# Weight streams in HBM as rows of 4096 bytes, two rows to a partition, in place of rows of 8192

## The chip, the cores and the metric

The kernel runs as one program on all 8 cores of a Trainium2 chip. Each core has a matrix engine (PE, whose weight loads are listed as PEld), a vector engine (DVE), a scalar engine (ACT), GpSimd (POOL), the SyncE queue (SP) and 16 DMA engines that move data between HBM, the memory outside the cores, and SBUF, the memory inside, which has 128 partitions. The metric is the device time of the slowest core in microseconds. The cores compute different tokens of the same sequence with the same program and do not talk to one another.

## The reference

Two layers of an encoder trunk over 512 tokens of width 1024, in float32. In each layer there are three sub-layers: a SwiGLU feed-forward block of inner width 2816, a mixer with four branches (attention in a window, pooling, a convolution module, a short gated convolution), and a second feed-forward block. Each is normed before, and shifted, scaled and gated by vectors that come from a conditioning vector c:

```python
cond = jax.nn.silu(c)
for l in range(DEPTH):
    mod = (cond @ ada_w[l] + ada_b[l]).reshape(b, N_MOD, 1, D_MODEL)
    ...
    h = modulate(rmsnorm(x, ffn1_norm[l]), sh1, sc1)
    x = x + 0.5 * g1 * swiglu(h, ffn1_wi[l], ffn1_wo[l])
    h = modulate(rmsnorm(x, mix_norm[l]), sh2, sc2)
    y = hybrid_mixer(h, cos, sin, w_in[l], w_gate[l], ...)
    x = x + g2 * y
    h = modulate(rmsnorm(x, ffn2_norm[l]), sh3, sc3)
    x = x + 0.5 * g3 * swiglu(h, ffn2_wi[l], ffn2_wo[l])
return x
```

What matters here is the volume of weights. The matrices of the feed-forward blocks and the mixer, and ada_w with its 1024 x 9216 numbers in each layer, are about 300 MB in float32, and every core needs all of them once.

## The kernel before

Each core takes 64 tokens of the output and computes up to 192 tokens (its own and those that they look back on). The host lays the weights out beforehand in `_lay_out`. Two streams result, both in HBM:

- `stream`: the matrices of the feed-forward blocks and the mixer, cut into tiles of 128 x 128 in the order in which PE uses them, 16 tiles to a block (`BLOCK`), 215 blocks of 1 MB. PE takes a tile as the one operand of a matmul (`weigh` at L575, `halves` at L593); in some feed-forward blocks ACT and DVE first split a half block into a high part (`w_hi`, L1002) and a low part (`ring_lo`, L1313), and PE multiplies three times (L678 to L680).
- `ada`: the matrices ada_w, two outputs' worth of rows of 1024 numbers to a partition, 72 blocks of 1 MB. DVE multiplies such a row with cond and sums it (L1268), two instructions to a block.

Both streams pass through the same 13 buffers of 1 MB in SBUF (`SLOTS`), which have the names `ring`, `ring_lo` and `ada_buf` depending on what lies in them. `load_order` sorts the 287 loads by the tile at which each is wanted, `slot_plan` gives each load a slot and says which earlier block must have been used up before. The SP queue walks through this plan (L525 to L539): it waits until the block before in the slot is used (`mod_cols` counts DVE's steps, `blocks_used` counts PE's blocks), and issues the load (L533 for ada, L535 for the stream). SP does nothing beside it but the small loads of the start (L519 to L524), the three masks after one of the blocks (L538), and the three stores of the output at the end (L542). A consumer waits for the count of its slot, `slot_loaded`, and each slot has a semaphore of its own. So the loads run at most 13 blocks ahead of what is used, in one fixed order.

In a block of `stream` the host wrote, for each of 128 partitions, the 16 tiles' rows behind one another: 16 x 128 numbers, or 8192 bytes without a gap. The load is then one row of 8192 bytes to a partition. The same holds for `ada` with 2 x 1024 numbers.

Of the kernel before, what the change touches and what calls it, by code (L numbers as in the profile page):

```python
# [34 lines left out]
P = 128  # L35
LAYERS = 2
SEQ = 512
D = 1024
# [57 lines left out]
BLOCK = 16  # L96
# [9 lines left out]
BLOCKS = LAYERS * LAYER_TILES // BLOCK  # L106
# [4 lines left out]
ADA_BLOCK = 2  # L111
# [116 lines left out]
def trunk_program(nc, io):  # L228
    ctx = ExitStack()
    with ctx:  # L230
        place = [(nc.sbuf_base + 31) // 32 * 32]

        def sb(name, shape, dt=F32):
            at = place[0]
            place[0] += (4 * int(np.prod(shape[1:])) + 31) // 32 * 32
            return nc.alloc_sbuf_tensor_at(name, shape, dt, offset=at)
# [3 lines left out]
        ring = [sb(f"ring{s}", [P, BLOCK, P]) for s in range(SLOTS)]  # L240
# [3 lines left out]
        ada_buf = [sb(f"ada_buf{s}", [P, ADA_BLOCK, D]) for s in range(SLOTS)]  # L244
# [80 lines left out]
        def sig(name, per_layer=1):  # L325
            return Signal(nc, ctx, name, per_layer)
# [4 lines left out]
        slot_loaded = [sig(f"slot_loaded{s}") for s in range(SLOTS)]  # L331
# [169 lines left out]
        use((l, "act_turn", len(ROUNDS) - 1), act_copied, 0, len(ROUNDS) - 1)  # L501
        use((l, "y_turn", 1), x_updated, l, 3 * DK - 1)
        bank_of = {key: ps[n % 8] for n, (key, _, _) in enumerate(uses)}

        def par_col(l, name, i=0):
# [11 lines left out]
        @block.sync  # L517
        def _(sp):
            sp.dma_start(cond[0:1, :], io["c"]).then_inc(cond_loaded.sem, 16)  # L519
            sp.dma_start(mats[:], io["mats"]).then_inc(cond_loaded.sem, 16)  # L520
            for dst, src in ((angle_i, "positions"), (freq, "freq"), (ada_bias, "ada_bias")):
                sp.dma_start(dst[:], io[src]).then_inc(small_loaded.sem, 16)
            sp.dma_start(x[:], io["x"]).then_inc(x_loaded.sem, 16)
            sp.dma_start(par[:], io["par"]).then_inc(par_loaded.sem, 16)  # L524
            for kind, i, slot, before in PLAN:  # L525
                if before is not None:
                    was, n = before
                    if was == "ada":
                        sp.wait_ge(mod_cols.sem, ADA_BLOCK * (n + 1))
                    else:  # L530
                        sp.wait_ge(blocks_used.sem, n + 1)
                if kind == "ada":
                    sp.dma_start(ada_buf[slot][:], io["ada"][i]).then_inc(slot_loaded[slot].sem, 16)  # L533
                else:
                    sp.dma_start(ring[slot][:], io["stream"][i]).then_inc(slot_loaded[slot].sem, 16)  # L535
                    if i == MASKS_AFTER:
                        for dst, src in ((valid, "valid"), (key_mask, "key_mask"), (per_window, "per_window")):
                            sp.dma_start(dst[:], io[src]).then_inc(masks_loaded.sem, 16)  # L538
            pieces = ((0, 4), (4, 7), (7, 8))  # L539
            for a, b in pieces:  # L540
                sp.wait_ge(x_updated.sem, x_updated(LAYERS - 1, 2 * DK + b - 1))
                sp.dma_start(io["out"][:, a:b, :], x[:, a:b, T - CHUNK:]).then_inc(out_stored.sem, 16)  # L542
            sp.wait_ge(out_stored.sem, 16 * len(pieces))

        @block.tensor
        def _(pe):
# [107 lines left out]
            def split_ffn(l, f):  # L654
# [73 lines left out]
                for kk in range(FK - LATE):  # L728
                    if kk == 4:
                        turn_act(len(SPLIT_ROUNDS) - 1)  # L730
                    for r, (first, _) in enumerate(SPLIT_ROUNDS):
                        if kk == first:
                            pe.wait_ge(act_lo_ready.sem, act_lo_ready(n, 2 * r + 1))
                    for c in range(2):
                        second(kk, c)
                    used(UP_HALVES + kk)
# [196 lines left out]
            def tail_ffn(l):  # L933
                norm(l, 2)

                def turn_act(r):
                    pe.wait_ge(tail_act_ready.sem, tail_act_ready(0, r))
                    out = claim((l, "act_turn", r))
                    for i in range(ROUNDS[r][1]):
                        mm = nc.tensor.transpose(out[:, i * P:i * P + P], tail_act[r % 2][:, i * P:i * P + P], ident)  # L940
                    mm.then_inc(act_turned.sem, 1)

                for r, (_, width) in enumerate(ROUNDS):
                    for side in ("tail_gate", "tail_up"):
                        out = claim((l, side, r))
                        for kk in range(DK):
                            if (r, side) == (0, "tail_gate"):
                                pe.wait_ge(h_ready.sem, h_ready(l, DK + kk))
                            halves(out[:, 0:width * P], h[:, kk, OUT[l]:], width, kk == 0, kk == DK - 1,
                                   tail_ffn_done if kk == DK - 1 else None)  # L950
                        if r and side == "tail_gate":
                            turn_act(r - 1)
                out = claim((l, "y", 1))
                turned = 0
                for kk in range(FK):
                    if kk == 3:
                        turn_act(len(ROUNDS) - 1)
                    while turned < len(ROUNDS) and kk >= ROUNDS[turned][0]:
                        pe.wait_ge(act_copied.sem, act_copied(0, turned))
                        turned += 1  # L960
                    halves(out, act_in[:, kk, 0:CHUNK], 4, kk == 0, kk == FK - 1, y_done if kk == FK - 1 else None)
                turn_y((l, "y_turn", 1), 1)
# [749 lines left out]
def _lay_out(inputs):  # L1712
    f = {name: np.asarray(a) for name, a in inputs.items()}
# [6 lines left out]
    stream = []  # L1720
# [27 lines left out]
    for l in range(LAYERS):  # L1748
# [62 lines left out]
    i = np.arange(P)  # L1811
# [2 lines left out]
    turn[low + HD // 2, low] = -1.0  # L1814
    turn[low, low + HD // 2] = 1.0
    shared = {
        "stream": np.stack(stream).reshape(BLOCKS, BLOCK, P, P).transpose(0, 2, 1, 3),
        "ada": f["ada_w"].transpose(0, 2, 1).reshape(-1, ADA_BLOCK, P, D).transpose(0, 2, 1, 3),
        "ada_bias": f["ada_b"].reshape(-1, P).T,
        "c": f["c"].reshape(1, D),  # L1820
        "freq": np.tile((10000.0 ** (-np.arange(0, HD, 2, dtype=np.float32) / HD)).astype(np.float32), 4)[:, None],
# [39 lines left out]
```

## Time and profile before

| | |
|---|---|
| median of 3 runs | 929.17 us (926.29 to 940.01) |
| the profiled execution | 928.48 us |
| its span, slowest core (core 6) | 926.7 us |
| spans of the 8 cores | 918.4 to 926.7 us |
| PE busy | 764.9 us, 83% |
| PEld busy | 624.6 us, 67% |
| DVE busy | 535.9 us, 58% |
| ACT busy | 263.6 us, 28% |
| queue of SP's transfers | 303.16 MB, 96.9% of 16 engines' span |
| HBM read | 302.88 MB, 327 GB/s over the span |

Busy times of engines overlap and do not add up to the span. The share of a DMA queue is the time that its packets took on the 16 DMA engines over 16 times the span. A packet of a load is one row that lies without a gap on both sides. In the strip of 40 slices each digit is a share in tenths for a fortieth of the span, 23.2 us. In the waits, a line says how long the engine named first stood still until the engine or transfer named second released it. SPq is the SyncE queue that issues the DMAs.

### The profile page before, as it was taken

The page shows a single profiled execution, that of the slowest core. Times are in us where ns is not written, and L with a number is a line of the kernel's source. Part 1 is how long each engine was busy: PE and PEld are TensorE (multiplying, and loading weights), DVE is VectorE, ACT ScalarE, POOL GpSimd, SP SyncE. Part 2 cuts the span into 40 slices and gives each one's busy share as a digit, 9 for nine tenths or more (in the row PEclk, how much of TensorE's full clock was granted, in tenths as well). Part 3 has the DMA queues.
Part 4 walks back from the last instruction along what each step waited for, and adds up shares of the span by engine and source line. Part 5 has one row for each costly group of instructions (what it writes and reads, how often), then busy time and mean ns, then how long its engine had stood idle before and what let it go on. Part 6 is the DMA issues. An engine that isn't in the chain of part 4 may idle for free.

```text
span 926.7 us, 11454 instructions; the slowest of 8 cores (918.4 to 926.7 us)
## 1 busy us (share of the span) xinstructions
PE 764.9 (83%) x4575; PEld 624.6 (67%) x4575; DVE 535.9 (58%) x1119; ACT 263.6 (28%) x432; POOL 0.2 (0%) x4
## 2 busy tenths in 40 slices
PE   3198997899899697999799978999899756577665
PEld 2187887899899597999688767878799311132231
DVE  4735553443579994643798879989599452310000
ACT  2100000000111025111786768868420130030000
POOL 0000000000000000000000000000000000000000
PEclk8599999999989799999899999999999978979999
DMA  8999999999999899999999999999999969999996
GB/s 253 335 338 334 334 338 340 338 338 333 336 341 337 275 328 341 341 332 336 340 341 338 338 337 344 339 333 341 340 330 327 341 229 330 342 343 338 341 339 216
DMA packets 43750, 303.88 MB, mean 328 GB/s; under 512 B 5937, under 2 KB 6577, under 8 KB 6962
## 3 DMA queue, kind: packets, MB, share of 16 engines
q1 hardware_dynamic: 43698, 303.16, 96.9%
q8 instruction: 36, 0.59, 0.2%
q14 instruction: 16, 0.13, 0.1%
HBM read 302.88 MB, written 0.26 MB: 327 GB/s over the span
## 4 chain that ended last, share of the span: by engine, by line
DMA 47%; PE 27%; DVE 18%; ACT 4%; issue 2%; SPq 2%; DVEq 0%; ACTq 0%
DMA ring<-stream_in 44%; PE bank L575 12%; DVE ada_buf L1268 5%; PE bank L678 5%; PE bank L679 4%; PE bank L680 4%; DMA ada_buf<-ada_in 3%; DVE conv_out L1468 3%; DVE odd_taps L1468 3%; SPq L533 1%; DVE ring_lo L1313 1%; ACT w_hi L1002 1%; PE bank L593 1%; DVE q_root L1477 1%; ACT square L992 1%
## 5 line engine op out<-in xcount | busy, mean ns | idle before, releaser
L575 PE MATMUL bank<-h,ring 128*128 128x128 f32 (+2 forms) x2176 | 311.5, 304 | 49.4 <-ACT h L1020 31.2
L575 PEld LDWEIGHTS bank<-h,ring 128*128 128x128 f32 x2176 | 303.2, 197 | 60.7 <-ACT h L1020 28.3
L1268 DVE SCALAR_TENSOR_TENSOR ada_buf<-ada_buf,cond 128x1024 f32<-128x1024 f32 x144 | 171.0, 1217 | 6.3 <-DMA ada_buf<-ada_in 6.3
L1313 DVE TENSOR_TENSOR ring_lo<-ring,w_hi 128x1024 fp32r<-128x1024 f32 x132 | 154.9, 1219 | 18.0 <-ACT w_hi L1002 15.3
L1002 ACT ACTIVATE w_hi<-ring 128x1024 fp32r<-128x1024 f32 x132 | 135.2, 1058 | 49.5 <-PE bank L678 26.5
L593 PE MATMUL bank<-ring,h 128*64 128x512 f32 (+2 forms) x384 | 79.9, 557 | 37.0 <-DMA ring<-stream_in 35.1
L593 PEld LDWEIGHTS bank<-ring,h 128*64 128x64 f32 x384 | 27.0, 146 | 86.8 <-DMA ring<-stream_in 49.1
L678 PE MATMUL bank<-w_hi,h_hi 128*128 128x512 f32 x192 | 74.4, 388 | 12.4 <-DVE h_lo L1302 7.1
L680 PE MATMUL bank<-ring_lo,h_hi 128*128 128x512 f32 x192 | 73.3, 382 | 0.0
L679 PE MATMUL bank<-w_hi,h_lo 128*128 128x512 f32 x192 | 73.2, 381 | 0.0
L1342 DVE SCALAR_TENSOR_TENSOR x<-bank,mod_gate,x 128x128 f32<-128x128 f32 (+2 forms) x48 | 13.7, 334 | 92.6 <-PE bank L609 46.4
L575 PE MATMUL bank<-first_act,ring 128*128 128x192 f32 x352 | 58.0, 327 | 2.2 <-DMA ring<-stream_in 2.1
L575 PEld LDWEIGHTS bank<-first_act,ring 128*128 128x128 f32 x352 | 57.1, 190 | 3.1 <-DVE first_act L1362 1.8
L1362 DVE TENSOR_TENSOR first_act<-silu,bank 128x192 f32<-128x192 f32 x22 | 7.8, 354 | 79.1 <-ACT silu L1043 79.1
L678 PEld LDWEIGHTS bank<-w_hi,h_hi 128*128 128x128 f32 x192 | 37.2, 194 | 22.2 <-issue 9.5
L1043 ACT ACTIVATE silu<-bank 128x192 f32<-128x192 f32 x22 | 7.3, 331 | 129.0 <-PE bank L575 129.0
L680 PEld LDWEIGHTS bank<-ring_lo,h_hi 128*128 128x128 f32 x192 | 37.1, 193 | 7.0
L679 PEld LDWEIGHTS bank<-w_hi,h_lo 128*128 128x128 f32 x192 | 37.3, 194 | 6.6
L1468 DVE SCALAR_TENSOR_TENSOR conv_out<-z,par,conv_out 128x128 f32<-128x128 f32 (+1 forms) x120 | 37.2, 310 | 0.0
L1436 DVE TENSOR_TENSOR tail_act<-tail_act,bank 128x512 f32<-128x512 f32 (+2 forms) x4 | 2.1, 520 | 58.9 <-PE bank L593 58.9
L678 PE MATMUL bank<-w_hi,act_hi 128*128 128x512 f32 x88 | 34.5, 392 | 0.9 <-DVE ring_lo L1313 0.9
L1468 DVE SCALAR_TENSOR_TENSOR odd_taps<-z,par,odd_taps 128x128 f32<-128x128 f32 (+1 forms) x112 | 34.7, 310 | 0.0
(179 smaller groups left out, 641.6 us busy)
## 6 DMA issues: line engine op xcount, KB each, us to landing
ring<-stream_in SPq DMA_DIRECT2D x215, 1024.0 KB, 27.6
ada_buf<-ada_in SPq DMA_DIRECT2D x72, 1024.0 KB, 25.5
x<-x_in SPq DMA_DIRECT2D x1, 768.0 KB, 7.5
mats<-mats_in SPq DMA_DIRECT2D x1, 256.0 KB
per_window<-per_window_in SPq DMA_DIRECT2D x1, 256.0 KB, 27.1
par<-par_in SPq DMA_DIRECT2D x1, 218.0 KB, 8.2
key_mask<-key_mask_in SPq DMA_DIRECT2D x1, 128.0 KB, 25.9
out_x<-x SPq DMA_DIRECT2D x1, 128.0 KB, 2.0
```

Source lines behind the costliest of these rows:

```text
L533: sp.dma_start(ada_buf[slot][:], io["ada"][i]).then_inc(slot_loaded[slot].sem, 16)
L575: mm = nc.tensor.matmul(out, ring[slot_at(b)][:, i, :], rhs, start=start, stop=stop)
L593: mm = nc.tensor.matmul(out[CHUNK * j:CHUNK * j + CHUNK, :], tokens, ring[slot_at(b)][:, i:i + width, :].rearrange("p i m -> p (i m)"), st ...
L678: release(nc.tensor.matmul(result, a1, w1, start=first, stop=False))
L679: release(nc.tensor.matmul(result, a2, w1, start=False, stop=False))
L680: return nc.tensor.matmul(result, a1, w2, start=False, stop=last)
L992: S.activation(square[:, m, t0:], x[:, m, t0:], ACT.Square).then_inc(square_ready.sem, 1)
L1002: S.activation(w_hi[g % HI_BUFS][:], ring[slot_at(b)][:, i:i + HALF_BLOCK, :], ACT.Copy).then_inc(hi_done.sem, 1)
L1268: V.scalar_tensor_tensor(w, w, 1.0, cond[:], ALU.mult, ALU.mult, accum_out=mods[:, i:i + 1]).then_inc(mod_cols.sem, 1)
L1313: V.tensor_tensor(ring_lo[slot_at(b)][:, i:i + HALF_BLOCK, :], ring[slot_at(b)][:, i:i + HALF_BLOCK, :], w_hi[g % HI_BUFS][:].bitcast(F32) ...
L1342: V.scalar_tensor_tensor(x[:, m, t0:], y, mod_gate[:, g, m:m + 1], x[:, m, t0:], ALU.mult, ALU.add).then_inc(x_updated.sem, 1)
L1468: ins = V.scalar_tensor_tensor(sums[t % 2], src, w, sums[t % 2], ALU.mult, ALU.add)
```

## The change

In the host's layout each block now is written as two halves behind one another. The first half holds, for all 128 partitions, the first 8 tiles' rows (for ada: the first row of 1024 numbers), 4096 bytes for each partition; then comes the second half, 512 KiB further on, with the other 4096 bytes of each partition. The DMA of a block has a source pattern of 128 partitions x 2 rows x 1024 numbers and puts both rows of a partition behind one another in the slot, where the data lies exactly as before. Number, size and order of the transfers, slots, waits and all computing stay as they are.

```diff
@@ -530,9 +530,9 @@
                 if kind == "ada":
-                    sp.dma_start(ada_buf[slot][:], io["ada"][i]).then_inc(slot_loaded[slot].sem, 16)
+                    sp.dma_start(ada_buf[slot][:], io["ada"][i].rearrange("e p d -> p e d")).then_inc(slot_loaded[slot].sem, 16)
                 else:
-                    sp.dma_start(ring[slot][:], io["stream"][i]).then_inc(slot_loaded[slot].sem, 16)
+                    sp.dma_start(ring[slot][:].rearrange("p (e i) m -> p e i m", e=2), io["stream"][i].rearrange("e p i m -> p e i m")).then_inc(slot_loaded[slot].sem, 16)
@@ -1814,8 +1814,8 @@
-        "stream": np.stack(stream).reshape(BLOCKS, BLOCK, P, P).transpose(0, 2, 1, 3),
-        "ada": f["ada_w"].transpose(0, 2, 1).reshape(-1, ADA_BLOCK, P, D).transpose(0, 2, 1, 3),
+        "stream": np.stack(stream).reshape(BLOCKS, 2, BLOCK // 2, P, P).transpose(0, 1, 3, 2, 4),
+        "ada": f["ada_w"].transpose(0, 2, 1).reshape(-1, ADA_BLOCK, P, D),
```

## Rows read from the trace of the kernel before

**Rows 1.** The page, parts 2 and 3: rates in 40 slices, packets, queue.

```profile
DMA  8999999999999899999999999999999969999996
GB/s 253 335 338 334 334 338 340 338 338 333 336 341 337 275 328 341 341 332 336 340 341 338 338 337 344 339 333 341 340 330 327 341 229 330 342 343 338 341 339 216
DMA packets 43750, 303.88 MB, mean 328 GB/s; under 512 B 5937, under 2 KB 6577, under 8 KB 6962
...
q1 hardware_dynamic: 43698, 303.16, 96.9%
```

**Rows 2.** The page, part 6: issues, KB each, median us to landing.

```profile
ring<-stream_in SPq DMA_DIRECT2D x215, 1024.0 KB, 27.6
ada_buf<-ada_in SPq DMA_DIRECT2D x72, 1024.0 KB, 25.5
```

**Rows 3.** The DMA view of 400 to 700 us.

```profile
DMA packets 13905, 101.37 MB, mean 338 GB/s; under 512 B 1544, under 2 KB 1544, under 8 KB 1544
...
q1 hardware_dynamic: 13884, 101.10, 99.2%
```

**Rows 4.** Stages of core 6: us, busy by engine, PEclk, DMA share, GB/s.

```profile
100.00:150.00 50.00, 43.90 (x254) 39.39 (x252) 26.81 (x52) 4.45 (x11) 0.00 (x0) 1.00 1.00 335
350.00:400.00 50.00, 47.58 (x411) 46.96 (x412) 28.58 (x76) 16.62 (x32) 0.00 (x0) 0.97 1.00 339
550.00:600.00 50.00, 44.05 (x198) 35.91 (x197) 45.53 (x61) 40.96 (x56) 0.00 (x0) 0.97 0.99 339
800.00:850.00 50.00, 35.92 (x150) 13.54 (x150) 10.35 (x30) 8.92 (x23) 0.00 (x0) 0.90 0.99 340
```

**Rows 5.** Waits for landed data, us in total, times, longest.

```profile
PEld bank L593 <- DMA ring<-stream_in: 83.6, 39, 8.0
PE bank L593 <- DMA ring<-stream_in: 61.4, 42, 7.1
ACT w_hi L1002 <- DMA ring<-stream_in: 21.4, 13, 9.9
PE bank L575 <- DMA ring<-stream_in: 16.2, 14, 4.0
DVE ada_buf L1268 <- DMA ada_buf<-ada_in: 6.3, 7, 2.5
```

**Rows 6.** The same stages view, 750 to 760 us, cores 0, 1, 6 and 7.

```profile
750.00:760.00 10.00, 4.63 (x22) 1.30 (x20) 7.14 (x20) 1.12 (x2) 0.00 (x0) 0.97 1.02 361
750.00:760.00 10.00, 6.36 (x24) 2.01 (x22) 7.12 (x24) 0.72 (x2) 0.00 (x0) 0.84 0.73 229
750.00:760.00 10.00, 4.78 (x16) 1.45 (x14) 6.90 (x22) 0.73 (x2) 0.00 (x0) 0.73 0.74 242
750.00:760.00 10.00, 4.40 (x20) 1.30 (x20) 5.70 (x14) 1.11 (x2) 0.00 (x0) 1.00 1.02 380
```

**Rows 7.** DMA view of 235 to 237.5 us, then microseconds of the stages view.

```profile
DMA packets 179, 0.92 MB, mean 366 GB/s; under 512 B 21, under 2 KB 47, under 8 KB 78
...
q1 hardware_dynamic: 179, 0.92, 104.6%
...
234.00:235.00 1.00, 1.00 (x8) 1.00 (x7) 1.00 (x3) 0.00 (x0) 0.00 (x0) 1.00 0.91 315
236.00:237.00 1.00, 1.00 (x8) 1.00 (x8) 0.00 (x0) 0.00 (x0) 0.00 (x0) 1.00 1.14 399
```

**Rows 8.** DMA view of 8 to 10 us.

```profile
DMA packets 171, 0.47 MB, mean 237 GB/s; under 512 B 25, under 2 KB 126, under 8 KB 161
...
q1 hardware_dynamic: 171, 0.47, 91.9%
```

**Rows 9.** SP's issues: start and us in the chain; then durations and landing of L535.

```profile
4.38 1.33 SPq L533
5.74 0.74 SPq L533
...
L535 SPq DMA_DIRECT2D ring<-stream_in x215: 327/328/6733, 10.5 to 886.8; - x108
...
DMA to landing us min/median/max: 6.4/27.6/35.9
```

**Rows 10.** SP's own waits, us in total, times, longest.

```profile
SPq L535 <- DVE ada_buf L1268: 219.2, 38, 24.2
SPq L535 <- PE bank L679: 169.7, 60, 9.8
```

**Rows 11.** The stages view of core 6, 760 to 770 us.

```profile
760.00:770.00 10.00, 3.25 (x12) 0.76 (x8) 2.83 (x7) 0.38 (x1) 0.00 (x0) 0.84 1.00 313
```

## The prediction

> **What bounds the kernel now.** I read the page's share of DMA and its rates first, then the queue's own view, then the stages, then the waits. The profiled execution took 928.48 us with a span of 926.7 us on the slowest core, so 1.8 us lie around the span; the median of the runs shown is 929.17 us, 0.7 us above it. Sums below are made against 928.5.
>
> The page has the 16 DMA engines busy in nearly every slice, with 328 GB/s over the whole span, and the SP queue alone holds them for 96.9% of it [rows 1]. Both weight streams go through that queue: 215 transfers of ring and 72 of ada_buf, 1 MB each, 287 in all [rows 2]. In the 300 us from 400 to 700 the rate is 338 GB/s at a share of 99.2% [rows 3]. So 303.16 MB at 338 GB/s are 897 us of the 926.7, and only 30 us are something else: the start, two short gaps, and the tail.
>
> The compute engines are close behind. From 350 to 400 us PE is busy for 47.58 of 50 us, from 550 to 600 it is PE 44.05 and DVE 45.53 [rows 4]. Accordingly the waits on landed weights before 720 us are small (PE L575 16.2 us, ACT L1002 21.4, DVE L1268 6.3, together 44 us), while in the tail after 720 us PE and its weight load wait for ring over and over, 61.4 us and 83.6 us that mostly lie beside each other [rows 5]. A slower stream is therefore paid for everywhere; a faster one in full only in the tail.
>
> What limits the stream itself? Not the engines alone. In the 10 us from 750 on, core 6 draws 242 GB/s and its neighbour core 7 reaches 380 at a full share; core 1 draws 229 and core 0 reaches 361 [rows 6]. When one core of a pair asks for less the other gets more, so the 338 of the steady stretch is a share of something that two cores use. Per row: 0.992 x 16 x 300 us over 13,884 - 1,544 packets (the 1,544 under 512 B are mostly the small writes that report completion) is 386 ns for 8192 bytes [rows 3]; at 380 GB/s and share 1.02 it is 352 ns [rows 6]. 34 ns of each row are waiting for the shared part.
>
> **The change, part by part.** Bytes, number of transfers, slots, waits and the order of everything are the same. On PE, DVE, ACT and POOL nothing changes; on SP the same instructions stand in the same order, with a pattern of 128x2x1024 elements for 128x2048. What changes is the number of rows: 287 x 128 = 36,736 more of them, 2,296 for each of 16 engines, and where they lie: the two rows of a partition are 128 x 4096 bytes = 512 KiB apart in memory.
>
> *Cost of a row more.* The trace has no 4096-byte rows in the stream, so I bound it from stretches with shorter ones. The nearest is 235 to 237.5 us, where the masks pass in the middle of the running stream: 179 packets, 78 under 8 KB, of these 21 under 512 B, so 57 short rows and 101 whole ones, and it ran at 366 GB/s and a share of 1.046 [rows 7]. 2.5 us x 16 x 1.046 = 41.8 us of engine time; 101 x 386 ns = 39.0 us go to whole rows, 2.8 us remain, 49 ns for each short row. They carry (0.92 - 0.83) MB / 57, about 1.6 KB, which at 8192 bytes in 386 ns would be 77 ns. So a short row costs 28 ns less than its bytes are due. The other end is 8 to 10 us, the cold start: 171 packets, 25 under 512 B, 10 whole, 136 short, 29.4 us of engine time (share 0.919) [rows 8]; less 10 x 386 ns that is 187 ns a row for 2.85 KB, due 134 ns: 53 ns more. Times 2,296 rows the ends are -64 us and +122 us. One microsecond beside another already differs by 315 to 399 GB/s there [rows 7], which is more than the 28 ns, and the cold start mixes first reads with everything else. I am nearest to the running stream and take 0. What hides it: even if an added row costs an engine a few ns, there are 34 ns of waiting in each old row that it can fill. Without this cover the price is 2.3 us for every ns.
>
> The Trainium skill speaks against the change here: in "Perfetto Trace Analysis", section DMA Optimizations, larger contiguous transfers saturate memory better, and going from 2 KB to 4 or 8 KB is named as a gain. The row from 235 us does not bear that out for this kernel. By that rule the sum would move towards the slow rival.
>
> *Issue on SP.* A transfer issued to a free queue takes SP 0.33 us, and back to back at the start 0.74, once 1.33 [rows 9]. If that doubles with the rows it is 0.7 to 1.5 us and at most 2.7, where a transfer needs 3.1 us to pass: nothing, since the engines stay fed.
>
> *Depth of the queue.* Median time from issue to landing is 27.6 us [rows 2]; at 3.1 us each that is 9 transfers under way, at most 35.9 / 3.1 = 11.6 [rows 9], and issues of up to 6733 ns show SP held up by a full queue [rows 9]. If the queue counts rows, it will hold about 6 transfers, the landing falls to some 18 us, and SP stands in its issues instead of in its waits for slots (169.7 us on PE L679, 219.2 on DVE L1268 [rows 10]). Behind SP stand only more loads and, at the end, the three stores. The cost is 0: the 13 slots and not the queue say how far loading runs ahead, every transfer ahead of a late slot is issued while the queue drains, and 6 transfers are 18 us of work. The gaps at 310 and 745 us remain, for they come from slots that DVE frees late (24.2 us at the longest).
>
> *Sum:* 0 + 0 + 0. **Forecast: 929 us, no change**, with its own range 915 to 943 (1.5% of rate each way).
>
> **Rivals.**
> 1. *The shared memory serves shorter rows better.* For it: the engines could do 380 when left alone [rows 6], and the stretch with short rows ran at 366 [rows 7]. Against it: that stretch is 2.5 us. I price it halfway from 338 to 366, 352 GB/s (+4.1%). The stream falls from 897 to 861 us. Of 28 us before 720 us only what is now waited for can come back (44 us of waits, and PE close to its own bound [rows 4]): half to all, 14 to 28. After it 8. Result 893 to 907, say 900: over 2% faster. The Trainium skill has a page on this: "DMA: Bandwidth & Descriptors", in the section on the iDMA fabric, gives about 702 GB/s for two cores of a pair that load with 1 MiB per DMA and 4 KiB rows. That would be 351 a core where 8 KiB rows here show 338, and a time near 902 by the same working, as an estimate from that page.
> 2. *The shared memory serves them worse; this is the case on the slow side.* The place is the stream of the whole kernel: each engine hops between two areas 512 KiB apart, so each pair has twice as many places open, and the cores hinder each other. For it: the rate at a full share is not fixed; right after the gap, from 760 to 770 us, core 6 has 313 GB/s at share 1.00 [rows 11] with 8192-byte rows. Against it: four stages from 100 to 850 us hold 335 to 340 [rows 4]. The end is 313 (-7.4%, 969 us of stream, 1000 us in all); halfway, at 326, the stream takes 930 us, 33 more, all of it on the path: 961. It decides from 331 GB/s on: 2.1% less rate is 18.6 us. The Trainium skill points the same way: "DMA: Bandwidth & Descriptors", Latency and other measured facts, has copies with a row pitch of 512 KiB at 207 GB/s and padded ones at 214, 3.3% apart; whether it holds for a hop inside one partition's pair of rows no row here shows. As an estimate from that page the time would be about 958.
> 3. *The engines pay for each row.* From 42 ns a row (34 hidden, then 8 x 2.3 = 18.6 us) it is over 2% slower; at the cold start's 53 ns it is 19 x 2.3 = 44 us, 972. Only a cold stretch speaks for it.
> 4. *Nothing changes because the rows are joined again* and packets stay at 8192 bytes: 929.
>
> **How the numbers follow.** Forecast 0.48 and rival 4 0.02, both within 2% (a smaller difference than about 2% this kernel's runs do not tell from none). Rival 1 0.27, of it a few per cent of chance below 896. Rival 2 0.18, rival 3 0.05. Faster 0.27, same 0.50, slower 0.23. The range from 896 to 958 takes in the forecast's own range, the larger part of rival 1 and rival 2 up to just under its halfway price; about one in ten is left out on each side.
>
> **What would show it.** After the change the page should list about 80,000 packets (43,750 + 36,736). The rate from 400 to 700 us decides all: 335 to 342 means no change, 348 or more rival 1, 331 or less rival 2 or 3. Between the last two the neighbour tells: with a pair's other core quiet, rival 3 keeps the rate low, rival 2 does not. The landing time of ring should fall to some 18 us and SP's waits for slots shrink, with no effect on the span. PE's waits on ring in the tail should stay at 60 and 84 us. I am wrong if the rate moves by more than 2%, or if it stands and the share of busy DMA falls, which would make the shallower queue the cause.

## The result: 2.4% slower

The changed kernel takes 950.85 us as the median of 4 runs (950.32 to 956.93), against 932.2 us for the kernel before in all 4 of its runs. The ratio is 1.0239, with a 95% interval from 1.0206 to 1.0273: slower. (Here and below the times are medians of all runs; in some runs some of the cores have a lower granted clock of PE than the others and take longer, and the ratios leave those runs out.) Its profiled execution took 951.16 us, 22.7 us more than the one that the prediction was made against. The forecast of 929 us was wrong. The time lies inside the range of 896 to 958, on the side that had 23% of the chances, and it is inside because the range was drawn up to the price of rival 2, whose mechanism turned out not to be the one at work.

Parts 2, 3 and 6 of the page of the changed kernel answer to [rows 1] and [rows 2]:

```profile
DMA  8999999999999999999999999999999969999995
GB/s 247 338 323 336 319 333 328 329 328 324 328 334 326 317 324 330 327 331 332 334 323 332 326 334 327 331 326 331 327 328 314 332 195 339 332 328 334 331 328 198
DMA packets 80486, 303.88 MB, mean 320 GB/s; under 512 B 5937, under 2 KB 6577, under 8 KB 80434
...
q1 hardware_dynamic: 80434, 303.16, 97.1%
...
ring<-stream_in SPq DMA_DIRECT2D x215, 1024.0 KB, 23.0
ada_buf<-ada_in SPq DMA_DIRECT2D x72, 1024.0 KB, 23.0
```

The 36,736 added rows are there (80,486 packets for 43,750), the bytes are the same, and the DMA engines are busy for 97.1% of the span, as before. They are not starved; they are as busy as ever and move less in the same time. The view of the DMA from 400 to 700 us has the number that the prediction named as the one that decides:

```profile
DMA packets 25571, 98.79 MB, mean 329 GB/s; under 512 B 1502, under 2 KB 1502, under 8 KB 25550
...
q1 hardware_dynamic: 25550, 98.51, 99.4%
```

329 GB/s instead of 338 [rows 3], at a share of 99.4% instead of 99.2%. By the same working as in the prediction, 0.994 x 16 x 300 us over 25,550 - 1,502 packets is 198.4 ns for a row of 4096 bytes, 397 ns for 8192 bytes, where it was 386: 11 ns more for each of 2,296 rows of an engine is 25 us, about the 22.7 by which the profiled execution is longer. The loss is spread evenly over the stages, from 7 to 9 GB/s in each, as core 4's stages show beside [rows 4] (columns as there):

```profile
100.00:150.00 50.00, 44.51 (x258) 40.04 (x256) 25.74 (x52) 4.45 (x11) 0.00 (x0) 1.00 0.99 327
350.00:400.00 50.00, 44.76 (x373) 43.95 (x373) 26.18 (x70) 20.28 (x47) 0.00 (x0) 0.93 1.00 332
550.00:600.00 50.00, 42.95 (x189) 34.42 (x188) 41.60 (x61) 36.24 (x50) 0.00 (x0) 0.97 0.99 330
800.00:850.00 50.00, 33.88 (x136) 12.67 (x138) 15.77 (x39) 9.23 (x24) 0.00 (x0) 0.83 1.00 332
```

The computing engines have the same work to do and now wait more for it. The waits on landed weights, beside [rows 5]:

```profile
PEld bank L593 <- DMA ring<-stream_in: 88.2, 40, 7.5
PE bank L593 <- DMA ring<-stream_in: 67.2, 45, 6.6
PE bank L575 <- DMA ring<-stream_in: 51.6, 19, 28.1
ACT w_hi L1002 <- DMA ring<-stream_in: 21.5, 8, 10.1
```

One of the waits of PE at L575 is 28.1 us long. The kernel before has a wait of 28.0 us there, which its trace puts down to ACT, so the 51.6 is not 35 us of new waiting but about 7. PE's waits in the tail grew by 5.8 us, from 61.4 to 67.2.

### The profile page after: what moved, and what is told of

Its sections match the earlier page's. It is cut to its first block, busy times and chain, and to the rows that moved or that the text cites. A ratio compares the mean times of both kernels' runs of the same rounds, so it can differ in the third digit from the quotient of the medians.

```text
span 949.4 us, 11454 instructions; the slowest of 8 cores (939.5 to 949.4 us)
## 1 busy us (share of the span) xinstructions
PE 771.2 (81%) x4575; PEld 627.5 (66%) x4575; DVE 536.3 (56%) x1119; ACT 263.7 (28%) x432; POOL 0.2 (0%) x4
## 2 busy tenths in 40 slices
DMA packets 80486, 303.88 MB, mean 320 GB/s; under 512 B 5937, under 2 KB 6577, under 8 KB 80434
## 3 DMA queue, kind: packets, MB, share of 16 engines
q1 hardware_dynamic: 80434, 303.16, 97.1%
## 4 chain that ended last, share of the span: by engine, by line
DMA 46%; PE 26%; DVE 18%; SPq 4%; ACT 3%; issue 2%; DVEq 0%; ACTq 0%
DMA ring<-stream_in 46%; PE bank L575 12%; DVE ada_buf L1268 4%; PE bank L678 4%; PE bank L679 4%; PE bank L680 4%; DVE conv_out L1468 3%; DVE odd_taps L1468 3%; DVE ring_lo L1313 2%; SPq L533 2%; SPq L535 1%; PE bank L593 1%; ACT w_hi L1002 1%; DVE q_root L1477 1%; ACT square L992 1%
## 5 line engine op out<-in xcount | busy, mean ns | idle before, releaser
L575 PE MATMUL bank<-h,ring 128*128 128x128 f32 (+2 forms) x2176 | 312.7, 305 | 54.8 <-DMA ring<-stream_in 47.7
L575 PEld LDWEIGHTS bank<-h,ring 128*128 128x128 f32 x2176 | 304.3, 197 | 66.2 <-ACT h L1020 28.5
L575 PE MATMUL bank<-first_act,ring 128*128 128x192 f32 x352 | 58.5, 327 | 4.0 <-DMA ring<-stream_in 4.0
L575 PEld LDWEIGHTS bank<-first_act,ring 128*128 128x128 f32 x352 | 57.1, 190 | 5.4 <-DMA ring<-stream_in 4.0
L1468 DVE SCALAR_TENSOR_TENSOR conv_out<-z,par,conv_out 128x128 f32<-128x128 f32 (+1 forms) x120 | 37.5, 312 | 0.0
L1436 DVE TENSOR_TENSOR tail_act<-tail_act,bank 128x512 f32<-128x512 f32 (+2 forms) x4 | 2.1, 521 | 61.4 <-PE bank L593 61.4
## 6 DMA issues: line engine op xcount, KB each, us to landing
key_mask<-key_mask_in SPq DMA_DIRECT2D x1, 128.0 KB, 14.1
```

Of the source, the lines that this page charges most:

```text
L575: mm = nc.tensor.matmul(out, ring[slot_at(b)][:, i, :], rhs, start=start, stop=stop)
L1468: ins = V.scalar_tensor_tensor(sums[t % 2], src, w, sums[t % 2], ALU.mult, ALU.add)
```

## Three theories, and experiments that tell them apart

- **R**: each row costs its DMA engine a fixed time beside its bytes, and nothing hides it.
- **P**: the place costs it, because the two rows of a partition lie 512 KiB apart.
- **C**: the memory that two cores share sets the pace, the engines' own time hides in the waiting for it, and the loss came from something else in the kernel, such as the shallower queue.

What led to R are the single packets of the traces, on all 8 cores; the views above only have their sums. The commonest duration is taken here as the undisturbed one: in the kernel before it is 309 ns for 8192 bytes, 234 ns for the 6144 of x, 84 ns for the rows of 2048 (one of the masks is among them) and 46 ns for 1024; in the changed kernel it is 159 ns for 4096. These five lie, within 1 ns, on a line of bytes at 27.3 GB/s plus 9 ns. The mean of all packets lies above the commonest one by 77.2 ns for each 8192 bytes before the change, and by 77.4 ns after it. This excess is called the waiting in what follows. It did not shrink to make room for the added 9 ns.

The prediction wanted to tell rival 2 from rival 3 by stretches in which the other core of a pair is quiet. There are only a few of them, of some 3 us, in either trace, too few to show 9 ns, so experiments have to do it.

The kernel before took 925.7 us in one group of runs and 946.1 in another, on another chip. So each group of runs is compared with runs of the kernel before that were made with it, on the same chip. In the code below `...` marks what is left out, and in the four versions that follow ada is laid out in the same way as stream.

### In the whole kernel: place against number of rows

**Two rows, side by side.**

```diff
-                    sp.dma_start(ring[slot][:], io["stream"][i]).then_inc(slot_loaded[slot].sem, 16)
+                    sp.dma_start(ring[slot][:].rearrange("p (e i) m -> p e (i m)", e=2), io["stream"][i][:, :, 0:D]).then_inc(slot_loaded[slot].sem, 16)
...
-        "stream": np.stack(stream).reshape(BLOCKS, BLOCK, P, P).transpose(0, 2, 1, 3),
+        "stream": np.pad(np.stack(stream).reshape(BLOCKS, BLOCK, P, P).transpose(0, 2, 1, 3).reshape(BLOCKS, P, 2, D), ((0, 0), (0, 0), (0, 0), (0, 64))),
```

> 4096-byte rows, two to a partition as in the change, but the two lie behind one another in HBM (256 bytes of filling between them, so that they stay two rows) instead of 512 KiB apart. Theory R (every row costs an engine about 9 ns beside its bytes, and no waiting hides it): the placement does not matter, 329 GB/s from 400 to 700 us and about 951 us, as with the change. Theory P (it is the hop of 512 KiB that makes the shared memory slower): 338 GB/s and about 929 to 932 us, as before the change. A time in the middle would mean both.

Measured: 950.31 us against 925.7, ratio 1.0286 (1.0205 to 1.0368). Some cores had a lower granted PE clock, in both kernels. Cores with a mean clock of 0.94 or more took 934.4 us on average (17 of them) against 912.5 (43): 21.9 us more, which is about the loss of the change. The DMA view from 400 to 700 us:

```profile
DMA packets 25901, 100.04 MB, mean 333 GB/s; under 512 B 1522, under 2 KB 1522, under 8 KB 25882
...
q1 hardware_dynamic: 25882, 99.78, 99.3%
```

It is 333 and not 329, and there is no trace of the kernel before from this chip to set beside it. The time speaks for R. The rate left a doubt, which the runs on the hop of 512 KiB below take up.

**Four rows.**

```diff
-                    sp.dma_start(ring[slot][:], io["stream"][i]).then_inc(slot_loaded[slot].sem, 16)
+                    sp.dma_start(ring[slot][:].rearrange("p (e i) m -> p e i m", e=4), io["stream"][i].rearrange("e p i m -> p e i m")).then_inc(slot_loaded[slot].sem, 16)
...
-        "stream": np.stack(stream).reshape(BLOCKS, BLOCK, P, P).transpose(0, 2, 1, 3),
+        "stream": np.stack(stream).reshape(BLOCKS, 4, BLOCK // 4, P, P).transpose(0, 1, 3, 2, 4),
```

> 2048-byte rows, four to a partition, in four areas 256 KiB apart: 3 x 36,736 = 110,208 more rows than before, 6,888 for each engine. Theory R: 6,888 x 9 ns = 62 us, 991 us or so, 316 GB/s from 400 to 700 us (386 + 27 = 413 ns for 8192 bytes). If the waiting for the shared memory hid part of it (the cover that the prediction counted on), clearly less: the engine's own time for 8192 bytes would be 336 ns, still under the 386 that they take. Theory P: more areas, shorter hops, slower than before but tied to no number of rows; somewhere from 945 to 970.

Measured: 986.68 us against 925.7, 61 us more; ratio 1.0661 (1.0593 to 1.0729). R had said 62. From 400 to 700 us:

```profile
DMA packets 48084, 95.71 MB, mean 319 GB/s; under 512 B 1457, under 2 KB 1457, under 8 KB 48065
...
q1 hardware_dynamic: 48065, 95.46, 99.4%
```

0.994 x 4800 us over 46,608 rows is 102.4 ns, 410 ns for 8192 bytes, where R had 413. Three times the added rows cost 61 us, where two rows cost 22 to 25.

**Rows of 8192 far apart.**

```diff
-                    sp.dma_start(ring[slot][:], io["stream"][i]).then_inc(slot_loaded[slot].sem, 16)
+                    sp.dma_start(ring[slot][:], io["stream"][i // 64, :, i % 64]).then_inc(slot_loaded[slot].sem, 16)
...
+    def apart(a):
+        a = np.concatenate([a, np.zeros((-len(a) % 64,) + a.shape[1:], a.dtype)])
+        return a.reshape((-1, 64) + a.shape[1:]).transpose(0, 2, 1, 3, 4)
...
-        "stream": np.stack(stream).reshape(BLOCKS, BLOCK, P, P).transpose(0, 2, 1, 3),
+        "stream": apart(np.stack(stream).reshape(BLOCKS, BLOCK, P, P).transpose(0, 2, 1, 3)),
```

> 8192-byte rows, one to a partition and transfer as before the change, but the rows of neighbouring partitions lie 512 KiB apart in HBM (64 blocks side by side), so an engine hops by 512 KiB after every row and the whole transfer is spread over 64 MB. Theory R: no more rows, so 338 GB/s and 929 to 932 us. Theory P: at least as slow as the change, 951 us or more, since every row is followed by such a hop.

Measured: 978.82 us against 925.7, ratio 1.0598 (1.0533 to 1.0663). This fell out as P said and against R's 929 to 932: place can matter a great deal. From 400 to 700 us:

```profile
DMA packets 13153, 95.89 MB, mean 320 GB/s; under 512 B 1461, under 2 KB 1461, under 8 KB 1461
...
q1 hardware_dynamic: 13134, 95.63, 98.9%
```

It acts in another way, though: the commonest packet stays at 309 ns, and the waiting above it is 99 ns, for 77 in the trace of the kernel before. In the changed kernel it was the other way round, the commonest packets grew and the waiting stayed. Both effects exist; only one of them is the change's.

**Fewer rows: two blocks in one transfer.** There are 12 slots in 6 pairs, and the plan gives out pairs.

```diff
-SLOTS = 13
+SLOTS = 12
...
-                    sp.dma_start(ring[slot][:], io["stream"][i]).then_inc(slot_loaded[slot].sem, 16)
+                    if i == BLOCKS - 1:
...
+                    else:
+                        sp.dma_start(ring2[slot][:], io["stream"][i // 2]).then_inc(slot_loaded[2 * slot].sem, 16)
```

> The other direction: two blocks of one stream are loaded by one transfer of 2 MB into two neighbouring slots, one row of 16384 bytes to a partition; 12 slots in 6 pairs in place of 13, and a pair is loaded again only when both its blocks are used. 18,300 fewer rows, 1,144 for each engine. Theory R: the stream runs at 342 GB/s instead of 338 (16384 bytes take 9 ns less than two rows of 8192), 10 us less of streaming, 919 us if the coarser slots cost nothing; they may well cost more than that at the two gaps and at the start, up to some 940. The rate at a full share is what tells. Theory P: no difference in the rate, 338 GB/s, and a time of 929 or more. That rows of 16384 are cut in two again would show as the old number of packets.

Measured: 949.1 us (941.7 to 958.01) against 925.7, ratio 1.0239 (1.015 to 1.0328). It is slower, whether by more than 2% is open, and above the 940 at which I had put the upper end. The page, and the DMA view from 400 to 700 us:

```profile
DMA  8999999999875699999999999999976999899995
GB/s 259 344 338 340 341 343 343 334 332 338 302 264 178 212 321 338 348 344 345 349 346 340 340 346 345 349 342 346 342 281 248 323 336 291 289 337 348 348 348 212
...
DMA packets 7053, 102.79 MB, mean 343 GB/s; under 512 B 776, under 2 KB 776, under 8 KB 776
...
q1 hardware_dynamic: 7033, 102.52, 98.5%
```

From 400 to 700 us, where the engines are busy, the rate is 343 GB/s (R had 342). But slices 11 to 14 and several of 30 to 35 sink, to as low as 178. There the coarse slots come free late: from 260 to 350 us SP waits for a slot up to 20.3 us at a time, for 11.7 in the kernel before, and the engines have nothing to do.

### The disputed cost by itself

The stream alone: 288 transfers of 1 MB through 13 slots on all 8 cores. These kernels leave out all computing and return zeros, so no PE clock, no late slot and no plan can play a part. The loop below does all the loading. The versions differ in ROW and in the layout of `stream`, and the one with rows of 16384 bytes also makes 144 transfers of 2 MB through 6 slots.

```diff
+            for i in range(LOADS):
+                s, n = i % SLOTS, i // SLOTS
+                if n:
+                    sp.wait_ge(loaded[s], 16 * n)
+                sp.dma_start(slots[s][:], io["stream"][i].rearrange("e p d -> p e d")).then_inc(loaded[s], 16)
```

> The stream by itself: 288 transfers of 1 MB through 13 slots on all 8 cores, rows of 8192 bytes, nothing is computed and the output is zeros. The base of the three others. If the kernel's stream is paced as it looks, 338 to 342 GB/s and 890 to 900 us, 386 ns for a row on average, 309 ns the commonest.

> The same stream by itself with the layout of the change, two rows of 4096 bytes to a partition, 512 KiB apart; nothing is computed. Theory R (9 ns a row, added to whatever waiting there is): 2,304 rows more for each engine, 21 us more than with 8192. Theory C (the two cores share a memory that gives them 676 GB/s, and the engines' own time hides in the waiting; the loss in the kernel came from elsewhere, such as the shallower queue): the same time as with 8192, within 3 us.

> The same stream by itself with 144 transfers of 2 MB through 6 slots, rows of 16384 bytes; nothing is computed. Theory R: 1,152 rows fewer for each engine, 10 us less than with 8192. Theory C: the same time as with 8192. Without consumers the coarser slots cost nothing.

> The same stream by itself with rows of 1024 bytes, eight to a partition, 128 KiB apart; nothing is computed. The commonest packet of that size takes 46 ns, so eight take 370 ns: still less than the 386 ns that 8192 bytes take on average. Theory R: 7 x 9 = 63 ns more per 8192 bytes, 145 us more than with 8192, 1,040 us or so and about 293 GB/s. Theory C: all of it hides in the waiting, the same time as with 8192. A time in between says how much can hide.

The DMA views from 400 to 700 us, for rows of 8192, of 4096, of 16384 and of 1024 bytes in this order:

```profile
DMA packets 14015, 102.05 MB, mean 340 GB/s; under 512 B 1559, under 2 KB 1559, under 8 KB 1559
...
q1 hardware_dynamic: 14014, 102.04, 99.7%
```

```profile
DMA packets 25903, 99.87 MB, mean 333 GB/s; under 512 B 1524, under 2 KB 1524, under 8 KB 25902
...
q1 hardware_dynamic: 25902, 99.86, 100.0%
```

```profile
DMA packets 7078, 103.07 MB, mean 344 GB/s; under 512 B 787, under 2 KB 787, under 8 KB 787
...
q1 hardware_dynamic: 7077, 103.06, 99.8%
```

```profile
DMA packets 86470, 87.19 MB, mean 291 GB/s; under 512 B 1330, under 2 KB 86470, under 8 KB 86470
...
q1 hardware_dynamic: 86470, 87.19, 98.4%
```

| bytes in a row | us, median of 2 | mean span of the cores in the profiled execution | commonest packet, ns | for 8192 bytes | mean for 8192 bytes | waiting |
|---|---|---|---|---|---|---|
| 16384 | 899.88 | 894.3 | 611 | 305.5 | 382.1 | 76.6 |
| 8192 | 904.29 | 899.9 | 309 | 309 | 383.4 | 74.4 |
| 4096 | 920.84 | 917.9 | 159 | 318 | 392.8 | 74.8 |
| 1024 | 1045.74 | 1039.6 | 46 | 368 | 444.2 | 76.2 |

The means can be had from the views too: for 8192, 0.997 x 4800 us over 12,455 rows is 384.2 ns; for 4096, 4800 us over 24,378 is 196.9, or 393.8 for 8192 bytes; for 1024, 0.984 x 4800 over 85,140 is 55.5, or 444. The last column is the mean less the undisturbed time. It stays between 74 and 77 ns, whether the engine's own time is 306 or 368 ns. C is refuted: with rows of 1024 bytes the engines' 368 ns would still have fitted into the 383 that 8192 bytes took, and instead 61 ns came on top, 140 us on the cores' mean span (145 expected). The change's layout costs 18.0 us on the mean span (21 expected). Downwards R holds only in part: rows of 16384 bytes gained 5.6 us instead of 10, as the waiting grew by 2 ns. The base itself took 904.29 us, 4 more than the upper end that I had expected.

The queue's depth is cleared as well. With rows of 1024 bytes the time from issue to landing is the shortest of all, so the fewest transfers are under way, and still the engines are busy for 98.4%. The issues of L45, the line of the loop's `dma_start`:

```profile
DMA to landing us min/median/max: 8.0/14.1/18.6
```

### Does the hop of 512 KiB have a part?

> The stream by itself with rows of 8192 bytes once more (nothing is computed), so that the three others of this group have a base on the same chip: 900 us, within 5.

> The stream by itself in the layout of the change once more (nothing is computed), two rows of 4096 bytes 512 KiB apart: 18 us over the one with 8192.

> The stream by itself with two rows of 4096 bytes that lie behind one another (256 bytes of filling between them); nothing is computed. If the 512 KiB between the two rows cost nothing, the same time as with the change's layout, within 4 us. If the hop has a part in the loss, up to 18 us less, down to the time with rows of 8192.

> The stream by itself with rows of 8192 bytes that lie 512 KiB apart from partition to partition, 64 transfers side by side; nothing is computed. In the kernel this layout cost 54 us on undisturbed cores. If it is the memory that answers more slowly there: the commonest packet stays at 309 ns and the average grows by some 20 ns, 50 us over the one with rows side by side. If it was something in the kernel around it, the same time as that one.

```diff
-                sp.dma_start(slots[s][:], io["stream"][i].rearrange("e p d -> p e d")).then_inc(loaded[s], 16)
+                sp.dma_start(slots[s][:], io["stream"][i][:, :, 0:ROW]).then_inc(loaded[s], 16)       # side by side
+                sp.dma_start(slots[s][:], io["stream"][i // 64, :, i % 64]).then_inc(loaded[s], 16)    # 8192, far apart
```

Measured on one chip, median of 2 runs each: 903.8 us for 8192, 921.29 for the change's layout, 922.77 for rows of 4096 side by side, 1025.88 for 8192 far apart. The DMA views from 400 to 700 us of the last two:

```profile
DMA packets 25942, 100.03 MB, mean 333 GB/s; under 512 B 1523, under 2 KB 1523, under 8 KB 25941
...
q1 hardware_dynamic: 25941, 100.02, 99.8%
```

```profile
DMA packets 12454, 90.69 MB, mean 302 GB/s; under 512 B 1384, under 2 KB 1384, under 8 KB 1384
...
q1 hardware_dynamic: 12453, 90.68, 99.7%
```

Side by side or 512 KiB apart makes 1.5 us, in favour of apart. Both have 333 GB/s, so the doubt left by the first experiment is gone: P has no part in the change's loss that these runs could show. The layout that was far apart from partition to partition is bad by itself, 122 us (50 expected), with the commonest packet still at 309 ns and the waiting up from 74 to 119. Why a jump of 512 KiB between two rows of one partition costs nothing and one between the rows of neighbouring partitions so much is open. They differ in more than one point: in the first all 16 engines read within 1 MB, in the second over 64 MB, and there each row lies a multiple of 512 KiB from every other row of its transfer.

### A version with fewer rows and all its slots

Here 13 slots stay, and two blocks go into one transfer only where two neighbouring slots come free at about the same time.

```diff
+        late, slot = min((max(held[s][0], held[s + 1][0]), s) for s in range(SLOTS - 1))
+        two = (k >= SLOTS and kind == "weights" and k + 1 < len(loads) and loads[k + 1][0] == "weights"
+               and MASKS_AFTER not in (i, i + 1) and late <= best + JOIN_LATE)
...
+                    if many == 2:
+                        sp.dma_start(rings[:, slot * BLOCK:(slot + 2) * BLOCK, :],
+                                     io["pairs"][PAIRS.index(i)]).then_inc(slot_loaded[slot].sem, 16)
```

> The kernel before the change, unchanged, for its trace on the same chip as the next: 338 to 341 GB/s from 400 to 700 us, 386 ns for a row of 8192 bytes.

> Fewer rows without the coarse slots: 13 slots as before, 82 pairs of blocks of the stream that follow each other in the plan are loaded by one transfer of 2 MB with rows of 16384 bytes into two neighbouring slots; the rest stays single with rows of 8192. A joined transfer waits for both its slots. 656 rows fewer for each engine. Theory R: 5 to 6 us less of streaming, a rate of 341 to 343 GB/s from 400 to 700 us against 338 to 341 before on the same chip; about 0.994 of the time before if the joint wait costs nothing, 1.00 or a little above if, as in the version with 6 pairs of slots, loads that start later widen the gaps. Theory C (no effect of the number of rows): the same rate as before.

Measured: 948.15 us (14 runs) against 946.09 (17 runs of the kernel before), ratio 0.9999 (0.995 to 1.0049): the same. From 400 to 700 us, first the kernel before on this chip, then this one:

```profile
DMA packets 13803, 100.68 MB, mean 336 GB/s; under 512 B 1527, under 2 KB 1527, under 8 KB 1527
...
q1 hardware_dynamic: 13781, 100.39, 99.1%
```

```profile
DMA packets 7478, 97.56 MB, mean 325 GB/s; under 512 B 829, under 2 KB 829, under 8 KB 829
...
q1 hardware_dynamic: 7459, 97.31, 96.8%
```

The kernel before was 2 GB/s below the 338 to 341 that I had expected of it on this chip. The expected 341 to 343 GB/s did not come either: 325 at a share of 96.8% is 336 at a full one, 336 at 99.1% is 339. The joined rows' commonest packet is 611 ns, as it should be, but their mean is 386.2 ns for 8192 bytes, with 80.7 of waiting, while the kernel before has 384.0 on this chip. So for rows above 8192 bytes the little that is left of the cost of a row (3.5 ns for 8192 bytes) was eaten by more waiting, and some share of busy time went too. PE's mean granted clock was low on this chip, 0.90 in the trace before and 0.89 in this one on the slowest cores. From 400 to 700 us it was 0.91 in this one, and PE was busy for 283 of the 300 us, so PE may have set the time there and not the stream. How much of the missing gain is due to that I can't say. No version beats the kernel before.

## Why the prediction was wrong, step by step

- **What bounds the kernel: right.** The stream sets the time in the stages shown, and a slower one was paid for nearly in full: 2.7% less rate became 2.4% more time.
- **Cost of a row more: this is the step that failed.** I took 0 between ends of -28 and +53 ns. It is 9 ns in the engine (159 + 159 against 309), and 9.2 in the mean of all packets (395.4 against 386.2 ns for 8192 bytes), times 2,296 rows 21 us, by which the mean span of the 8 cores grew too (944.4 against 923.3 us). The nearer row, from 235 to 237.5 us [rows 7], held 57 short rows, and its own scatter was larger than what I looked for; I said so, and still let it decide for 0. The value lay between the ends, and the sentence behind it had the right price, 2.3 us for every ns. The trace of the kernel before already held the 9 ns, in the commonest packets instead of the sums: four rows of 2048 bytes at 84 ns are 27 ns more than one of 8192 at 309, 9 for each added row.
- **The cover: wrong in kind.** I took 386 ns beside 352 ns in a quiet stretch [rows 6] to be 34 ns that an engine waits anyway, and that more work of its own would fill. The waiting is not idle time of that sort. Over engine times from 306 to 368 ns it stayed at 74 to 77 ns for 8192 bytes: it goes with the bytes, comes on top and absorbed nothing. For the same reason the point at which rival 3 would decide was wrong, 42 ns a row. Without the cover it is the 8 ns that the prediction names in the same place, and 9 is just past it.
- **The rivals.** Rival 2 named about the right size (961, with 326 GB/s; it was 329) by the wrong mechanism: the hop costs nothing here, so that the size fits is luck. Rival 3, with 5% of the chances, had the right mechanism and put a row at 42 to 53 ns, about five times the 9 measured. Rival 1 and rival 4 did not come.
- **PE's waits on ring in the tail: wrong in a small way.** They were to stay at 60 and 84 us and grew to 67.2 and 88.2, as a slower stream makes them.
- **Issue on SP: right in having no cost.** Behind the first one, the ada issues back to back at the start took 0.66 to 1.08 us until the queue was full, for 0.45 to 1.33 before, and the engines stayed fed.
- **Depth of the queue: right in direction and in having no cost, off in size.** The landing fell from 27.6 to 23.0 us and not to 18, and SP's waits for slots shrank, beside [rows 9] and [rows 10]:

```profile
L535 SPq DMA_DIRECT2D ring<-stream_in x215: 367/2840/8424, 19.9 to 919.4; - x108
...
SPq L535 <- PE bank L679: 107.5, 48, 6.6
SPq L535 <- DVE ada_buf L1268: 106.3, 31, 18.7
```

SP now stands in its issues, with a median of 2.84 us for 0.33. 23.0 us at 3.19 us a transfer are 7.2 transfers, not 6, so the queue does not simply count rows. In the stream by itself, by the median time from issue to landing (33.9, 22.8 and 14.1 us), it held 10.9 transfers of 1 MB with rows of 8192 bytes, 7.2 with 4096 and 3.9 with 1024.

The Trainium skill, in "DMA: Bandwidth & Descriptors", Why small descriptors are slow (HBM only), gives a fixed overhead of some 3 cycles a packet beside one cycle for every 32 bytes. As an estimate from that page 4096 bytes twice would be 262 cycles for 259, 1.2% or 3.6 of the 309 ns. The traces agree that it is a fixed time for each packet and differ in its size, 9 ns or 2.9%. The 702 GB/s for two cores with 4 KiB rows that the same page of the Trainium skill has in its section on the iDMA fabric, and that I had weighed for rival 1, was not met: the stream by itself had 333 GB/s a core, 666 for two, with all cores at work. What the Trainium skill says in "Perfetto Trace Analysis", DMA Optimizations, and what I had set aside on the strength of 57 rows, had the sign right.

## What to carry to other kernels

Where a kernel is bound by a stream, the number of rows is a term of the sum: here each cost its DMA engine 9 ns, beside 37.5 ns for each KiB, and neither waiting for memory nor a deep queue hid it. An engine that was busy for 99% of the time with packets longer than their undisturbed duration had no slack; as long as the rows of neighbouring partitions lay side by side, the waiting was proportional to the bytes, and the cost of rows came on top. Rows of 8192 bytes were already at the flat end here: halving them cost 2.4%, and doubling them gave 5.6 us in the stream by itself and nothing in the kernel. The runs do not tell whether the 9 ns pass in reading, in writing or between two packets.

## What the runs showed of the hardware that I had not expected

- A DMA engine's undisturbed packet takes 9 ns plus its bytes at 27.3 GB/s: 46 ns for 1024 bytes, 84 for 2048, 159 for 4096, 309 for 8192; 16384 bytes take 611, 2 ns more than the line has for one packet.
- With both cores of a pair streaming, 73 to 77 ns of waiting are added for each 8192 bytes in the stream by itself, whatever the length of the rows.
- A layout in which the rows of neighbouring partitions lie 512 KiB apart lowers the stream by itself from 339 GB/s (rows of 8192 bytes on the same chip) to 302, and 512 KiB between the two rows of one partition do not lower it, at 333 either way. I can't tell from these runs which of the points that differ does it.
- SP's queue held 98, 122 and 254 packets for each engine with rows of 8192, 4096 and 1024 bytes. (These are estimates: the 10.9, 7.2 and 3.9 transfers under way, times the rows of an engine and one small packet for each transfer.) Neither bytes nor packets are what it counts alone.
